# A hybrid layer on one core: key norms spread by TensorE instead of through DRAM, and the group transfers of the mixer issued one step earlier

## The diff under test

The reciprocal norms of the keys, `rk` (128 tokens of a chunk on the partitions, 20 columns for five chunks and four heads), have to be multiplied along the tokens of `qkv`, which lie along the free axis. Before, PE turned `rk` once (step 8), ACT copied the rows to SBUF, SP stored them to DRAM and loaded them back broadcast over the partitions (step 12), and DVE multiplied in steps 11 and 12. After, PE transposes each of the 20 columns, broadcast, into PSUM (steps 8 to 10), and DVE multiplies from there in steps 9 to 11. Besides, the copies of the gate weights `wab` move from step 3 to step 2 on ACT and DVE; in SP's queue `prep_store` of a group moves one step earlier, `load_dt` too, both behind `load_erow`; `load_erow` of the first groups no longer waits for the multiplied keys; and `pack(0)` moves one step earlier.

```diff
-        krow = sb("krow", [NC * HEADS, P], F32, at=at_g + 22 * B + 512)
-        d_kn = nc.dram_tensor("d_kn", [NC, CW], F32).ap()
-        kn_of = lambda t: (Erow[0], Erow[1], QKp[0], QKp[1], qgp[0])[t]
...
@@ load_erow
                 if m > 1:
                     sp.wait_ge(qg_rdy[d], m - 1)
-                else:
-                    sp.wait_ge(qn_rdy, NC)
-                sp.wait_ge(st_rows, 16 * (GROUPS_DN + 2))
+                sp.wait_ge(st_rows, 16 * (GROUPS_DN + 1))
...
@@ SP, step n (g = n - PREP0 - 4)
-                if n == 12:
-                    sp.wait_ge(st_rdy, 2)
-                    sp.dma_start(d_kn.rearrange("t (h j) -> (t h) j", j=P), krow[:, :]).then_inc(st_rows, 16)
-                    sp.wait_ge(st_rows, 16 * (GROUPS_DN + 1))
-                    for t in range(NC):
-                        sp.dma_start(flat_of(kn_of(t)), d_kn[t:t + 1, :].to_broadcast([P, CW])).then_inc(in_kn, 16)
...
-                if 0 <= g - 1 < GROUPS_DN - 2:
-                    load_dt(*divmod(g + 1, 2))
-                if 0 <= g - 1 < GROUPS_DN:
-                    prep_store(g - 1)
                 if 0 <= g < GROUPS_DN - 2:
                     load_erow(*divmod(g + 2, 2))
-                if g == 6:
+                if 0 <= g < GROUPS_DN:
+                    prep_store(g)
+                if 0 <= g < GROUPS_DN - 2:
+                    load_dt(*divmod(g + 2, 2))
+                if g == 5:
                     pack(0)
...
@@ PE
-            def turn_norms():
+            def k_spread(t):
 
                 pe.wait_ge(st_rdy, 1)
-                pe.transpose(ps[4][0:NC * HEADS, 0:P], rk[:, :], ident[:, :]).then_inc(k_mm, 1)
+                if t > 1:
+                    pe.wait_ge(qn_rdy, t - 1)
+                for h in range(HEADS):
+                    i = HEADS * t + h
+                    last = pe.transpose(hs(ps[4 + t % 2], h), rk[:, i:i + 1].to_broadcast([P, P]), ident[:, :])
+                last.then_inc(k_mm, 1)
...
-                if n == 8:
-                    turn_norms()
+                if 8 <= n <= 10:
+                    for t in range(2 * (n - 8), min(2 * (n - 8) + 2, NC)):
+                        k_spread(t)
...
@@ ACT
-                if n == 3:
+                if n == 2:
                     act.wait_ge(in_wab, WAB_IN)
...
-                if n == 9:
-                    act.wait_ge(k_mm, 1)
-                    nc.scalar.activation(krow[:, :], ps[4][0:NC * HEADS, 0:P], ACT.Copy).then_inc(st_rdy, 1)
...
@@ DVE
-                if n == 3:
+                if n == 2:
                     dve.wait_ge(wab_h, 1)
...
-                if PREP0 <= n <= PREP0 + 1:
-                    dve.wait_ge(in_kn, KN_IN)
-                    for t in range(3 * (n - PREP0), min(3 * (n - PREP0) + 3, NC)):
+                if 9 <= n <= PREP0:
+                    for t in range(2 * (n - 9), min(2 * (n - 9) + 2, NC)):
                         kt = qkv[:, 4:8, t * P:t * P + P]
-                        nc.vector.tensor_tensor(kt, kt, kn_of(t)[:, :, :], ALU.mult).then_inc(qn_rdy, 1)
+                        dve.wait_ge(k_mm, t + 1)
+                        nc.vector.tensor_tensor(kt, kt, ps[4 + t % 2][:, :].rearrange("p (h j) -> p h j", h=HEADS), ALU.mult
+                                                ).then_inc(qn_rdy, 1)
```

More of the change, by code:

```diff
@@ L414, in hybrid_layer @@
         erow_rdy, dt_rdy, lt_rdy, qk_rdy = (pair(n) for n in ("erow_rdy", "dt_rdy", "lt_rdy", "qk_rdy"))
-        in_kn, KN_IN = cw_in[0], 16 * 20 + 16 * NC
         in_dt, in_erow, ADA_IN = ada_in[0:2], ada_in[2:4], 16 * 4
@@ L590, in load_out_rows @@
                         sp.wait_ge(op_rdy, 7 * SE[1])
-                        sp.wait_ge(st_rows, 16 * (GROUPS_DN + 2 + KD + 2))
+                        sp.wait_ge(st_rows, 16 * (GROUPS_DN + 1 + KD + 2))
                         for j in range(2):
@@ L2376, in strassen @@
                     r0 += 1
-                    dve.wait_ge(st_rows, 16 * (GROUPS_DN + 2 + KD + 2))
+                    dve.wait_ge(st_rows, 16 * (GROUPS_DN + 1 + KD + 2))
                 with dve.Fori(r0, SE[f] // 2 - 1) as r:
@@ L3034, in add_row @@
                 pool.dma_start(d_ex[2 * m + d], gc_rows(m, d), accum_op=ALU.add).then_inc(in_sum, 16)
-            pool.wait_ge(st_rows, 16 * (GROUPS_DN + 2))
+            pool.wait_ge(st_rows, 16 * (GROUPS_DN + 1))
             for m in range(NC):
```

## What the kernel has to compute

```python
def _mixer(h, w_in, ...):
    proj = h @ w_in
    cb, cc, ch, qkv, z, ab = jnp.split(proj, SPLITS, axis=-1)
    ...
    qkv = jax.nn.silu(_conv3(qkv, dn_conv_w))
    q, k, v = jnp.split(qkv, [DN_KEY, 2 * DN_KEY], axis=-1)
    q = _l2norm(q.astype(f32).reshape(B, L, DN_HEADS, DN_DK))
    k = _l2norm(k.astype(f32).reshape(B, L, DN_HEADS, DN_DK))
    ...
    g_f = -A[0] * jax.nn.softplus(ab[:, :, 0] + dtb[0])
    beta_f = jax.nn.sigmoid(ab[:, :, 1])
    ...
    o_f, s_f = _gated_delta(q, k, v, beta_f, g_f, s0_fwd)      # chunks of 128 tokens
    o_b, s_b = _gated_delta(rev(q), rev(k), rev(v), rev(beta_b), rev(g_b), s0_bwd)
    ...
# in _gated_delta, per chunk, head and direction
    diff = gc[..., :, None] - gc[..., None, :]
    decay = jnp.where(tril, jnp.exp(jnp.where(tril, diff, 0.0)), 0.0)
    lmat = jnp.where(strict, jnp.einsum('nbhcd,nbhed->nbhce', kb, kc) * decay, 0.0)
    qk = jnp.where(tril, jnp.einsum('nbhcd,nbhed->nbhce', qc, kc) * decay, 0.0)
    qg = qc * jnp.exp(gc)[..., None]
```

## Baseline

| | before |
|---|---|
| time, median of 3 (range), us | 1291.52 (1289.45 to 1291.98) |
| time of the profiled execution, us | 1289.45 |
| its span, us | 1287.7 |
| PE busy, us (share) | 1271.0 (99%) |
| DVE, ACT, POOL busy, us | 925.0, 553.3, 97.3 |
| granted TensorE clock, mean | 0.999 |
| PE share of the chain that ended last | 87% |
| PE idle in 680 to 720 us, us | 2.26 (37.74 busy of 40.00) |
| PE's one wait for a low half (`w_lo`) in 484 to 560 us, at 517.47, us | 0.40 |
| weight load of the mixer (512 KB), median from issue to landing, us | 4.5 |

### Profiler output for the unedited kernel

The page is one execution under the profiler, slowest core; times in us unless marked ns, Lnnn a source line. Parts: engine busy times, 40 slices in busy tenths (PEclk is TensorE's granted clock), DMA queues, the critical chain, the costliest instruction groups (busy, mean ns, idle before and its releaser), DMA issues.

```text
span 1287.7 us, 23042 instructions
## 1 busy us (share of the span) xinstructions
PE 1271.0 (99%) x8861; PEld 1221.2 (95%) x8861; DVE 925.0 (72%) x1537; ACT 553.3 (43%) x920; POOL 97.3 (8%) x81
## 2 busy tenths in 40 slices
PE   8999999999999999999999999999999999999998
PEld 7889999999999999999999899999999999988886
DVE  5668887787887874667789867558988877771424
ACT  6514543445532224664433554346544443551223
POOL 0000000000000000002423663000000000000000
PEclk9999999999999999999999999999999999999999
DMA  9771423232476745248963552242243523274222
GB/s 373 297 269 31 117 79 98 67 96 63 142 213 186 219 128 142 83 119 194 275 186 90 149 156 82 67 77 72 66 130 100 143 68 98 65 186 105 69 82 98
DMA packets 238101, 170.02 MB, mean 132 GB/s; under 512 B 46305, under 2 KB 209606, under 8 KB 236998
## 3 DMA queue, kind: packets, MB, share of 16 engines
q1 hardware_dynamic: 234964, 165.51, 43.3%
q0 software_dynamic: 1440, 2.62, 1.4%
q10 hardware_dynamic: 1618, 0.81, 0.2%
HBM read 154.32 MB, written 19.83 MB: 135 GB/s over the span
## 4 chain that ended last, share of the span: by engine, by line
PE 87%; DVE 8%; ACT 2%; DMA 1%; issue 1%; SPq 0%; DVEq 0%; ACTq 0%
PE ps L1043 33%; PE ps L850 30%; PE ps L1472 11%; PE ps L1419 3%; PE ps L973 1%; PE ps L1405 1%; DMA w_raw<-in_w_ffn_in 1%; DVE w_lo L2108 1%; DVE sub_tmp L2632 1%; PE ps L1198 1%; DVE cv L2512 1%; PE ps L1185 1%; DVE pn L2177 1%; PE ps L918 1%; PE ps L1298 1%
## 5 line engine op out<-in xcount | busy, mean ns | idle before, releaser
L1511 ACT ACTIVATE w_hi<-w_raw 128x1024 fp32r<-128x1024 f32 (+1 forms) x101 | 105.1, 1041 | 312.2 <-PE ps L850 167.6
L2108 DVE TENSOR_TENSOR w_lo<-w_raw,w_hi 128x1024 fp32r<-128x1024 f32 (+1 forms) x101 | 124.2, 1230 | 127.9 <-ACT w_hi L1511 125.8
L850 PE MATMUL ps<-h_hi,w_hi 128*128 128x320 f32 x736 | 171.9, 315 | 0.7 <-DVE w_lo L2108 0.6
L850 PE MATMUL ps<-h_lo,w_hi 128*128 128x320 f32 x736 | 169.5, 311 | 0.0
L850 PE MATMUL ps<-h_hi,w_lo 128*128 128x320 f32 x736 | 169.2, 311 | 0.0
L850 PEld LDWEIGHTS ps<-h_hi,w_hi 128*128 128x128 f32 x736 | 123.7, 189 | 5.1 <-issue 4.8
L1043 PE MATMUL ps<-T_hi,S_hi 128*128 128x320 f32 x408 | 126.0, 309 | 0.0
L1043 PE MATMUL ps<-T_hi,S_lo 128*128 128x320 f32 x408 | 126.0, 309 | 0.0
L1043 PE MATMUL ps<-T_lo,S_hi 128*128 128x320 f32 x408 | 125.9, 309 | 0.0
L850 PEld LDWEIGHTS ps<-h_hi,w_lo 128*128 128x128 f32 x736 | 124.6, 189 | 0.0
L850 PEld LDWEIGHTS ps<-h_lo,w_hi 128*128 128x128 f32 x736 | 124.3, 189 | 0.0
(11 more groups left out here) (391 smaller groups left out, 2889.8 us busy)
## 6 DMA issues: line engine op xcount, KB each, us to landing
w_raw<-in_w_ffn_in SPq DMA_DIRECT2D x50, 512.0 KB, 4.7
cw_raw<-in_w_ada SPq DMA_DIRECT2D x40, 512.0 KB, 4.3
w_more<-in_w_ffn_in SPq DMA_DIRECT2D x34, 512.0 KB, 4.9
ada_w<-in_w_ada SPq DMA_DIRECT2D x16, 1024.0 KB, 8.8
w_raw<-in_w_ffn_out SPq DMA_DIRECT2D x30, 512.0 KB, 3.9
w_raw<-in_w_mix_in SPq DMA_DIRECT2D x28, 512.0 KB, 4.5
w_raw<-in_w_ffn_out SPq DMA_DIRECT2D x16, 448.0 KB, 4.0
w_raw<-in_w_mix_out SPq DMA_DIRECT2D x8, 512.0 KB, 4.0
```

The lines of the kernel that those rows point to most:

```text
L850: last = pe.matmul(to[a_slot][b], w, m[:, k0 + k, part[b]], start=start and k == 0 and n == 0, stop=stop and k == kt - 1 and n == 2)
L1511: nc.scalar.activation(w_hi[:, slot, 0:kt * P], w_raw[:, slot, 0:kt * P], ACT.Copy).then_inc(hi_ready, 1)
L2108: nc.vector.tensor_tensor(w_lo[:, slot, 0:kt * P], w_raw[:, slot, 0:kt * P], w_hi[:, slot, 0:kt * P].bitcast(F32), ALU.subtract).then_inc( ...
```

## On the chip

Run time went up by 0.58%.

| | before | after |
|---|---|---|
| time, median of 6 (range), us | 1292.07 (1289.45 to 1295.46) | 1300.28 (1297.45 to 1302.85) |
| ratio to before, 95% interval | | 1.0058 (1.0042 to 1.0075) |
| time of the profiled execution, us | 1289.45 | 1298.75 |
| its span, us | 1287.7 | 1297.0 |
| PE, DVE busy, us | 1271.0, 925.0 | 1276.1, 931.0 |

The kernel is slower: by 0.58% by the ratio, by 8.2 us (0.64%) by the medians of the table, and by 9.3 us between the two profiled executions. The execution profiled before is the fastest of its six, so the traces show a little more than the medians. Over all 23 recorded executions of after, 1297.45 to 1304.24 us, the median is 1298.75 us, 6.7 us above that of before.

The account below looks back on a forecast made before the run. PE was taken to bound the kernel, busy for 99% of the span at full clock. The terms 2.1 + 0.9 + 0.3 = 3.3 us gave 1294.8 us, range 1290.8 to 1297.6 us.

Parts of the forecast that it names:

- Twenty transposes for one: On PE's path, one transpose of the key norms becomes twenty, at 0.11 us per further one: about +2.1 us.
- the removed trip through DRAM: The key norms' store and five broadcast loads of 0.25 MB lie off the path, since PE almost never waits there.
- Moving the multiply of the keys: On DVE, the multiply only moves to earlier steps; no cost was added for it.
- Gate weights one step earlier: Copy pairs of 0.49 us on ACT and DVE delay an eviction and the low half PE waits for: +0.9 us.
- Late weight loads: SyncE's queue: stores delay the load sent at 667.55 by some 9 us; most fits into the slack, +0.3 us.
- A time near 1297 us by late weight loads: Alternative outcome: late weight loads in SyncE's queue stall PE by 2 to 3 us; no separate chance given.

Follow-up runs that it names:

- the spread alone: The kernel after with SyncE's queue order and the gate weights' step put back, leaving only PE's spread of the key norms: 1294.17 us, ratio 1.0009.

## Looking back

### Why the prediction was wrong in size and right in direction

**The main cause.** The change puts the stores of each group, and the pack of the first sub-blocks, ahead of the next weight load in SyncE's in-order queue. The load of unit 21 was sent at 645.34 us instead of 634.24. ACT's split of it started at 650.49 instead of 645.85 us, and DVE, which works in order, came to the product that PE needs 6.5 us late. With this order alone in the kernel before, the time was 1296.1 us against 1293.1, a ratio of 1.0029 (1.0015 to 1.0043), with PE idle for 4.4 us at that product. With the whole change but this one load sent first, the ratio was 1.0019 (1.0004 to 1.0035) instead of the whole change's 1.0043 (1.0027 to 1.0058) and 1.0058 (1.0042 to 1.0075). So the order of the transfers, and this one load above all, accounts for half to two thirds of the loss by these ratios; the transposes and the gate weights make up 2.5 us of the rest.

**Twenty transposes for one, forecast at 2.1 us: right.** They cost 2.1 us between unit 10 and unit 14, 0.11 us for each of the 19 that came in addition. With the spread alone the kernel took 1294.2 us, a ratio of 1.0009 whose interval (0.9986 to 1.0031) holds both this and nothing. That the removed trip through DRAM would bring nothing was right too: PE had not waited for it. Moving the multiply of the keys to reads from PSUM made no new wait.

**Gate weights one step earlier, forecast at 0.9 us: right mechanism, size off by half.** PE's wait for the low half of unit 4 grew from 0.40 to 1.05 us, but a wait of 0.21 us for the gate sums' input went, and 0.4 us is left. The low half starts at 515.88 us instead of 516.09, in a stage that begins 0.9 us earlier than before, so it moved by 0.7 us and not by 0.9; and the later wait that it replaced was not in the sum.

**Late weight loads, forecast at 0.3 us: the step that failed.** The forecast took it that a load sent some 9 us later, and landing 4.5 us after that, would almost fit into the slack. It measured 3.0 us alone, and 6.1 us between the two profiled executions. Two errors lie in it. The argument looked at the load of unit 25, in the last groups, which was sent 5.1 us later (672.61 instead of 667.55 us) and made no wait. It did not follow the queue to unit 21, where the stores of a group with two `d_lt` transfers and the pack's four stand together ahead of the load: 11.1 us of delay, landing after the time at which ACT was ready. And it asked whether PE's weights would be late. They were not: PE never waited for the low half of unit 21. What came late was everything behind it on DVE, since DVE takes its work in order and had little idle time from there on: it was busy for 63.1 of the 67.0 us from 660 to 727 us, when its first `W` came. PE then waited inside unit 21 for a product, not for weights. The wait of 3.4 us adds up: beyond the 1.99 us by which PE itself was late, the late load put 2.65 us on DVE's path and GpSimd 1.84 us (below), and 1.11 us of slack covered a part (before, the product was there at 653.40 us and PE took it up at 654.51 us). The lower clock behind the wait, of which the forecast said nothing, took another 2.9 us of PE's time: PE was 5.5 us later than before at the product and 8.4 us later six matmul groups behind it (666.22 against 657.77 us).

A time near 1297 us by late weight loads had been named as a possibility, with the right queue; it was too small, and it too had PE stall for weights. The time of 1300.3 us lies above the range, which ended at 1297.6.

**GpSimd made it worse.** Two groups of DVE's work behind the late low half took 1.47 and 2.85 us instead of 0.55 and 1.93 us, while POOL's two multiplies ran from 653.22 to 656.38 us. That is 1.8 us of the 6.5 us. Before, the last of these overlaps with POOL (653.80 to 657.31 us) fell behind the product; the late load had moved DVE's work into it. With the load of unit 21 sent first, the two groups fell almost wholly between POOL's multiplies and took 0.55 and 1.93 us again. The Trainium skill, in "SBUF — State Buffer", section "SBUF: two separate sides", says that VectorE and GpSimd share a port pair under an exclusive lock, so that a VectorE operation in a two-port mode, or one with two SBUF inputs beside a GpSimd operation that reads SBUF, and the GpSimd operation block each other. The trace agrees: each of the two grew by 0.92 us while POOL ran.

**The low clock is a symptom, with a small price of its own.** After the idle 3.4 us the granted clock was 0.50, 1.2 GHz of 2.4, until about 666 us, and the products took 3.4 us instead of 1.7. With that idle time filled by 13 matmuls the clock stayed at 1.00, and the kernel took 1298.2 us against 1299.0 with the idle time: ratios to before of 1.0041 and 1.0043. The Trainium skill, in "TensorE: Matmul & The Clock Gate", section "Part 1: The HAM clock gate (the "warmup" mystery)", has the same two levels, the lower one behind idleness; the trace agrees with the levels. DVE was busy for nearly all of the time behind the wait, so most of what PE lost there did not delay it. In the two traces DVE came from its product to its first `W` 1.0 us sooner with the clock held (65.82 against 66.83 us). The times can't tell a gain of that size from none.

**Open.** Some executions of several of these kernels, the one with the spread alone among them, are 6 to 10 us longer than their neighbours. In the two that were profiled, the fifth round of GpSimd's accumulating transfers began 6.4 and 7.4 us later than before and held up the queue of SyncE. Whether the change makes this more frequent was not settled.

### What to carry to other kernels

Moving a store "one step earlier" in an in-order queue moves every load behind it later: follow each load behind it to the engine that consumes it, at the most crowded step and not only at the last. The slack to compare with is that of the in-order engine that the load feeds, here DVE, busy for 94% of the rest of the stage, and not only that of the busiest engine. Late work can also fall beside another engine's work and grow by it, as it did here beside GpSimd's. Filling the idle gap on TensorE kept its clock up, and yet the medians differ by only 0.8 us, while the repair of the late load gave 3 to 5 us: repair the cause of the gap first.

### What the runs showed of the hardware

A full-precision matmul of 128x128 by 128 columns was recorded as two instructions of 0.11 us each (26 as 52 in 5.96 us), while a further transpose of the same size cost 0.11 us (eight take 1.04 us, four 0.60 us). The rounds of accumulating DMA in GpSimd's queue, each two transfers of 256 KB, were spaced 6.9 to 10.5 us apart, and that spacing varied from one execution to the next: 7.4 to 9.0 us before, 9.2 to 10.4 us in the long execution with the spread alone. DVE's groups of `cv` work took 0.55 and 1.93 us by themselves, and up to 1.47 and 4.05 us while GpSimd's multiplies ran.
